# Two convolution taps in every softmax of the mixers, and none among the pooling products

### Which function is being tuned?

```python
def conv_branch(u, w_dw, b_dw, ln_g, ln_b, w_pw):
    a, gt = jnp.split(u, 2, axis=-1)
    z = a * jax.nn.sigmoid(gt)
    z = lax.conv_general_dilated(z, w_dw[:, None, :], window_strides=(1,),
                                 padding=((CONV_K - 1, 0),), ...)  + b_dw   # CONV_K = 31
    z = jax.nn.silu(layer_norm(z, ln_g, ln_b))
    return z @ w_pw

def diff_attention(q, k, v, lam, lam_init, subln_g, rel_bias):
        ...
        p = jax.nn.softmax(logits, axis=-1)
        p = p[:, :, 0] - lam_full * p[:, :, 1]
        return jnp.einsum('bhqk,bkhv->bqhv', p.astype(v.dtype), v)

def pool_branch(u, w_grp, scale, w_o):
    ...                                       # windowed means, 4 groups of 256 features
    y = jnp.einsum('bsgc,gcd->bsgd', pooled, w_grp).reshape(B, S, POOL_D) * scale
    return y @ w_o
```

### What was edited?

The 40 equal steps become 36 steps of three taps on two feature tiles. Two more taps on two feature tiles, four instructions, are put into each of the eight heads of a mixer, after VectorE's row maximum and ahead of its wait for the exponentials, as long as taps are left (a feature tile has 30 on VectorE). The spread of the 36 steps no longer counts the four pool_w units, so that no step falls behind one of them. The first tap of a pair of feature tiles, which ScalarE computes, is issued at an earlier convolution step, when at most eight taps of the pair before are left.

```diff
-CONV_PARTS = 10
-CONV_TAPS = (CONV_K - 1) // CONV_PARTS
+CONV_STEP, CONV_BESIDE = 3, 2
+CONV_STEPS = 36
...
-    def spread(main, slots, evac_first=lambda kind, k: False, late=False):
+    def spread(main, slots, evac_first=lambda kind, k: False, late=False, counts=lambda u: True):
-        n = sum(kind == "unit" for kind, _ in main)
+        n = sum(kind == "unit" and counts(k) for kind, k in main)
...
-            seen += step[0] == "unit"
+            seen += step[0] == "unit" and counts(step[1])
...
+        def conv_taps(steps_):
+            f, tap, before, begun = 0, 1, None, None
+            for kind, k in steps_:
+                if kind not in ("conv31", "softmax") or f == NF:
+                    continue
+                if kind == "conv31" and begun is None:
+                    k["begin"], begun = 0, 0
+                n = min(CONV_STEP if kind == "conv31" else CONV_BESIDE, CONV_K - tap)
+                if kind == "conv31" and CONV_K - tap <= 8 and begun == f and f + 2 < NF:
+                    k["begin"], begun = f + 2, f + 2
+                assert begun >= f
+                k["taps"] = dict(l=l, f=f, tap=tap, n=n, before=before)
+                before, tap = tap, tap + n
+                if tap == CONV_K:
+                    f, tap, before = f + 2, 1, None
+            assert f == NF
...
-        S.extend(spread(main + last[:half], conv(range(0, NF, 2))))
+        conv = [[("conv31", dict(l=l, begin=None, taps=None))] for _ in range(CONV_STEPS)]
+        main = spread(main + last[:half], conv, counts=lambda u: u["w"] != "pool_w")
+        conv_taps(main)
+        S.extend(main)
...
         def vec_softmax(k):
...
                 dve.wait_ge(sems["act_attn"], at("sink_exp", k["cfg"], k["i"]))
+            if k.get("taps"):
+                vec_taps(**k["taps"])
             dve.wait_ge(sems["act_attn"], at("exps", k["cfg"], k["i"]))
...
         def vec_conv31(k):
...
+            if k["taps"]:
+                vec_taps(**k["taps"])
+
+        def vec_taps(l, f, tap, n, before):
...
+            for j in range(tap, tap + n):
+                for g in (f, f + 1):
...
+                    dve.scalar_tensor_tensor(out=CV[:, g, :], in0=o_m["zp"][:, g, j:j + T], scalar=col(f"dw{l}", 8 * j + g), in1=CV[:, g, :], op0=ALU.mult, op1=ALU.add).then_inc(sems["vec_conv"], 1)
+                    added[g] = up("vec_conv", ("conv_part", l, g, tap))
```

More of the change, by code:

```diff
@@ L567, in merge_attention @@
             merge(1, 4, "attn_o", "a", False)
-        def conv(features):
-            return [[("conv31", dict(l=l, f=f, part=part))] for f in features for part in range(CONV_PARTS)]
+        def conv_taps(steps_):
[14 more added lines that the diff above has]
+            assert f == NF
         glu((0,))
@@ L1641, in act_conv31 @@
         def act_conv31(k):
-            if k["part"]:
+            if k["begin"] is None:
                 return
-            act.wait_ge(sems["vec_conv"], at("glu", k["l"], k["f"]))
-            for f in (k["f"], k["f"] + 1):
+            act.wait_ge(sems["vec_conv"], at("glu", k["l"], k["begin"]))
+            for f in (k["begin"], k["begin"] + 1):
                 act.activation(CV[:, f, :], o_m["zp"][:, f, 0:T], ACT.Identity, scale=col(f"dw{k['l']}", f), bias=col(f"dw_b{k['l']}", f)).then_inc(sems["act_conv"], 1)
@@ L2216, in vec_conv31 @@
         def vec_conv31(k):
-            l = k["l"]
-            pair = (k["f"], k["f"] + 1)
+            if k["taps"]:
+                vec_taps(**k["taps"])
+        def vec_taps(l, f, tap, n, before):
             added = {}
[L2221 to L2229, removed]
+            dve.wait_ge(sems["act_conv"], at("conv0", l, f + 1))
+            for j in range(tap, tap + n):
+                for g in (f, f + 1):
+                    if g in added:
+                        dve.wait_ge(sems["vec_conv"], added[g])
+                    elif before is not None:
+                        dve.wait_ge(sems["vec_conv"], at("conv_part", l, g, before))
+                    dve.scalar_tensor_tensor(out=CV[:, g, :], in0=o_m["zp"][:, g, j:j + T], scalar=col(f"dw{l}", 8 * j + g), in1=CV[:, g, :], op0=ALU.mult, op1=ALU.add).then_inc(sems["vec_conv"], 1)
+                    added[g] = up("vec_conv", ("conv_part", l, g, tap))
             mark(("conv", l), "vec_conv")
```

### What does the profiler show before the change?

How to read it: one execution, slowest core, us unless ns; L and a number is a source line. 1 busy time by engine, 2 the same in 40 slices (tenths; PEclk the granted TensorE clock), 3 DMA queues, 4 the chain that set the end, 5 groups by cost and what they waited for, 6 DMA issues and landing times.

```text
span 2295.5 us, 43647 instructions
## 1 busy us (share of the span) xinstructions
PE 2176.9 (95%) x17856; PEld 2113.9 (92%) x17856; DVE 1695.1 (74%) x2698; ACT 1191.0 (52%) x1886; POOL 102.5 (4%) x104
## 2 busy tenths in 40 slices
PE   7898889999999999998999999999999989999998
PEld 6887889999999999888998999999998889999998
DVE  7676789788666589888775675666699888666664
ACT  6465545676454454555564544544544465545443
POOL 1100000011001000000000010010000000000110
PEclk9998899999999999999999999999999999999999
DMA  9854558466766676334664566566765345644754
GB/s 313 267 161 134 165 184 257 149 189 193 225 191 198 192 215 191 110 121 146 193 203 121 173 202 192 175 203 189 220 185 151 124 129 154 223 156 123 209 181 132
DMA packets 401190, 415.62 MB, mean 181 GB/s; under 512 B 18526, under 2 KB 389632, under 8 KB 400353
## 3 DMA queue, kind: packets, MB, share of 16 engines
q1 hardware_dynamic: 389153, 390.25, 55.6%
q0 software_dynamic: 11840, 22.58, 3.3%
HBM read 408.51 MB, written 4.27 MB: 180 GB/s over the span
## 4 chain that ended last, share of the span: by engine, by line
PE 70%; DVE 19%; ACT 6%; issue 3%; DMA 1%; SPq 0%; DVEq 0%; ACTq 0%
PE gemm_ps L1022 46%; PE gemm_ps L1025 18%; DVE weights_lo L1722 6%; DVE x_res L2228 4%; ACT weights_hi L1274 1%; ACT e L1504 1%; DVE h_lo L1895 1%; DVE neg_max L1987 1%; PE misc_ps L1201 1%; DMA raw_weights<-in_xattn_kv_dram 1%; PE misc_ps L1164 1%; DVE mod_partial L1855 1%; DVE y L1931 1%; PE gemm_ps L1005 0%; PE misc_ps L948 0%
## 5 line engine op out<-in xcount | busy, mean ns | idle before, releaser
L1722 DVE TENSOR_TENSOR weights_lo<-raw_weights,weights_hi 128x1024 fp32r<-128x1024 f32 (+1 forms) x704 | 834.8, 1198 | 354.7 <-ACT weights_hi L1274 351.4
L1274 ACT CAST weights_hi<-raw_weights 128x1024 fp32r<-128x1024 f32 (+1 forms) x704 | 717.0, 1032 | 582.7 <-PE gemm_ps L1022 410.4
L1022 PE MATMUL gemm_ps<-h_hi,weights_hi 128*128 128x256 f32 x3280 | 930.5, 284 | 15.3 <-DVE weights_lo L1722 5.7
L1022 PE MATMUL gemm_ps<-h_lo,weights_hi 128*128 128x256 f32 x3280 | 915.1, 279 | 0.0
L1022 PE MATMUL gemm_ps<-h_hi,weights_lo 128*128 128x256 f32 x3280 | 914.9, 279 | 0.0
L1022 PEld LDWEIGHTS gemm_ps<-h_hi,weights_hi 128*128 128x128 f32 x3280 | 621.1, 189 | 26.0 <-issue 15.5
L1022 PEld LDWEIGHTS gemm_ps<-h_lo,weights_hi 128*128 128x128 f32 x3280 | 622.5, 190 | 3.0 <-issue 2.7
L1022 PEld LDWEIGHTS gemm_ps<-h_hi,weights_lo 128*128 128x128 f32 x3280 | 621.8, 190 | 0.0
L2228 DVE SCALAR_TENSOR_TENSOR x_res<-zp,param_cols,x_res 128x256 f32<-128x256 f32 x480 | 196.4, 474 | 0.0
L1025 PE MATMUL gemm_ps<-weights_hi,hidh 128*128 128x256 f32 x688 | 189.9, 276 | 0.0
L1025 PE MATMUL gemm_ps<-weights_hi,hidl 128*128 128x256 f32 x688 | 189.9, 276 | 0.0
(11 more groups left out here) (348 smaller groups left out, 3025.8 us busy)
## 6 DMA issues: line engine op xcount, KB each, us to landing
raw_weights<-in_ffn_w_dram SPq DMA_DIRECT2D x256, 512.0 KB, 4.3
raw_weights<-in_w_in_dram SPq DMA_DIRECT2D x200, 512.0 KB, 3.8
raw_weights<-in_w_mod_dram SPq DMA_DIRECT2D x48, 512.0 KB, 5.2
raw_weights<-in_w_up_dram SPq DMA_DIRECT2D x44, 512.0 KB, 4.7
raw_weights<-in_xattn_kv_dram SPq DMA_DIRECT2D x32, 512.0 KB, 5.4
raw_weights<-in_w_out_dram SPq DMA_DIRECT2D x24, 512.0 KB, 4.4
raw_weights<-in_w_down_dram SPq DMA_DIRECT2D x20, 512.0 KB, 5.0
raw_weights<-in_w_branch_dram SPq DMA_DIRECT2D x16, 512.0 KB, 4.6
```

The lines of the kernel that those rows point to most:

```text
L1022: mm = pe.matmul(ps[:, c, 0:T], w[:, m, kt, c * P:(c + 1) * P], x[:, f, :], start=start, stop=stop_)
L1274: act.copy(unit_of(WH, m % SPLIT, u), unit_of(RAWB, u["raw"] % RAW, u)).then_inc(sems["weights_rounded"], 1)
L1722: dve.tensor_tensor(unit_of(WL, m % SPLIT, u), unit_of(RAWB, u["raw"] % RAW, u), unit_of(WH, m % SPLIT, u), ALU.subtract).then_inc(sems["w ...
```

### How fast was the old version?

| | before |
|---|---|
| time, median of 3 runs | 2295.35 us (2289.95 to 2296.89) |
| the profiled execution's own time | 2297.28 us |
| its span | 2295.5 us |
| TensorE busy (PE) | 2176.9 us, 95% |
| VectorE busy (DVE) | 1695.1 us, 74% |
| ScalarE busy (ACT) | 1191.0 us, 52% |
| the 480 tap instructions (DVE, x_res<-zp,param_cols,x_res) | 196.4 us, 474 ns each |
| mean granted TensorE clock | 0.982 |

### Faster or slower?

The edit saved 0.71% of the run time.

The changed kernel takes 2278.64 us (median of four runs, 2278.17 to 2280.57). Beside it the kernel before took 2293.89 us (four runs, 2289.95 to 2296.89). The ratio is 0.9929, with a 95% interval of 0.9909 to 0.995: about 15 us faster, and inside the range.

The account below looks back on a forecast made before the run. The head stretch was taken as bound by VectorE with the exponentials in series. Per mixer, 9.9 us filled against 1.7 us added left some 8; 6 was taken, 12 in two mixers, giving 2283 us, between 2272 and 2293.

Parts of the forecast that it names:

- VectorE sets the pace in the stretch of the heads, with the exponentials in series: Stretch of the heads, 975 to 1050 us: VectorE busy 66.67 of 75 us bounds it with ScalarE's exponentials, not TensorE.
- four taps take about 1.65 us, fit into the wait and do not delay the softmax: In a head: four taps, about 1.65 us, fit VectorE's 1.79 us wait for the exponentials without making the softmax later.
- six heads would fill 9.9 us a mixer: Heads of a mixer: taps fill VectorE's wait for the exponentials in six heads, 9.9 us of its time.
- 1.7 us of steps would be added: Head stretch: 36 steps over 64 units instead of 40 over 68 put about 0.7 step more there, 1.7 us.
- 6 us would show: Per mixer: of some 8 us left, 6 us is taken as gain, since not all TensorE idle time goes.
- the stretch of the glu can win nothing: Glu part of a mixer, 850 to 900 us: no gain, as TensorE is busy all 50 us and VectorE keeps up.
- taking the taps away from the pooling products counts as nothing: Pooling products: shortens TensorE's 4.19 us idle stretch ahead of one, but the taps then stand at other units; counted as nothing.
- crowded units or late probabilities could make it slower: Units where TensorE is just fed, and transposes: half a microsecond in each of 16 heads, 2303 us; slower by over 0.3%, 0.08.

Follow-up runs that it names:

- the kernel with neither part: Changed kernel without taps in the heads and with 40 steps dealt out over all units, ScalarE's earlier first tap kept; 2294.36 us, 0.9987 of the kernel before.

### Why was the prediction right?

**The cause.** Most of the gain of 15 us (ratio 0.9929) comes from VectorE computing convolution taps while it would otherwise wait for ScalarE's exponentials. In the two traces that wait falls from 14.3 to 2.5 us a mixer, and the stretch of the heads (from the first head's reciprocal to the sum for the layer norm) takes 279.9 instead of 290.5 us in the two mixers, 10.6 less; 10.1 of these are idle time of TensorE that is gone. With the same taps in the same heads, but put behind the wait, the kernel took 1.0009 times the time before, and the stretch 295.8 us; with the taps inside the wait and the pooling products left as they were, 0.995, and 282.5 us. The traces do not tie the rest of the 15 us to the change.

**That VectorE sets the pace in the stretch of the heads, with the exponentials in series: right.** TensorE was idle there for 15.6 and 13.9 us in the two mixers of before, and the stretch shortened by 6.4 and 4.2 us when VectorE's wait was filled.

**That four taps take about 1.65 us, fit into the wait and do not delay the softmax: right.** They take 1.67 us, and VectorE then waits 0.2 us more.

**That six heads would fill 9.9 us a mixer, that 1.7 us of steps would be added, and that 6 us would show: about right, 12 us forecast in two mixers and 10.6 measured in the stretch that it spoke of.** All eight heads take in taps, one of them half as many, and their waits shrink by 11.8 us a mixer. The added work was under-counted: six tap instructions, one step of 2.46 us, left the stretch ahead of the heads (114 there before, 108 after), and not 0.7 of a step. What does not show is in part VectorE's wait for rounded weights, which grew from 17.8 to 20.2 us in the first mixer and from 17.3 to 22.7 in the second. Rounding waits for TensorE in turn: ScalarE's casts of the weights waited 65.9 us for it in the first mixer, in both kernels. That this is what limits VectorE once its own wait is filled is likely, but not shown. That the whole mixers come out at just 12.0 us less in the traces is luck: 3.6 us less ahead of the heads and 2.2 more behind them were not forecast.

**That the stretch of the glu can win nothing, since TensorE is busy all 50 us and VectorE keeps up: not refuted, though that part is 2.8 and 0.8 us shorter.** TensorE's idle time there fell by only 0.3 us in the two mixers together. The rest is how fast TensorE went through products of one form. Rows of the glu, start:end, length, then busy us (instructions) of TensorE, its weight loads, VectorE, ScalarE and GpSimd, the granted clock, and DMA; first the two mixers of the kernel before:

```profile
830.00:860.00 30.00, 30.00 (x257) 30.00 (x256) 29.18 (x51) 13.48 (x16) 0.00 (x0) 1.00 0.63 196
1662.00:1692.00 30.00, 30.00 (x268) 30.00 (x267) 29.33 (x52) 14.23 (x17) 0.00 (x0) 1.00 0.64 198
```

Then the first mixer of the changed kernel:

```profile
823.00:853.00 30.00, 30.00 (x267) 30.00 (x266) 29.82 (x53) 14.09 (x16) 0.00 (x0) 1.00 0.63 197
```

And both mixers of the kernel with the taps behind the wait:

```profile
824.00:854.00 30.00, 30.00 (x268) 30.00 (x267) 29.34 (x52) 14.23 (x17) 0.00 (x0) 1.00 0.65 199
1659.00:1689.00 30.00, 30.00 (x257) 30.00 (x257) 29.04 (x51) 13.63 (x16) 0.00 (x0) 1.00 0.63 195
```

In 30 us TensorE takes either 257 or 267 to 268 matmuls, at the same granted clock. The kernel before shows both, in two mixers with the same tap work, and so does the kernel with the taps behind the wait. In the first row every matmul starts 117 to 119 ns after the one before, in the second 112 to 114 ns, with no longer gap: these are not waits for VectorE, which would stand at the starts of units. So the shorter glu of the changed kernel's first mixer (TensorE busy for 99.78 instead of 103.30 us) cannot be put down to VectorE's work, and what selects the pace no run shows. What the tap work does decide there is TensorE's idle time: with all taps crowded into fewer units and none in the heads it was 3.3 and 2.8 us, in the kernel before 0 and 1.7, and with the taps in the heads and steps still among the pooling products, which leaves 102 instead of 114 tap instructions ahead of the heads, 0 and 0.

The Trainium skill, "Perfetto Trace Analysis", section "Identifying the Most-Contended Engine", says that a matmul's busy share is no good measure of how near TensorE is to its limit; this trace agrees, with 30.00 us busy of 30.00 for 257 matmuls and for 268.

**That taking the taps away from the pooling products counts as nothing: right, as far as the runs resolve it.** Alone it gave 1.0008 (0.9994 to 1.0022), though it cut TensorE's wait there from 4.19 to 2.06 us: work that leaves one unit of VectorE's queue is paid for at another. Against the kernel with neither part, at 0.9987 (0.9976 to 0.9998), it even lost some 4 us. Whether it adds something on top of the filled wait stays open: the intervals of the whole change (0.9909 to 0.995) and of the taps in the heads alone (0.993 to 0.997) overlap, and the first and middle parts of the mixers take 482.0 and 482.9 us.

**That crowded units or late probabilities could make it slower: not seen in the change.** The crowding exists, as TensorE's 3.3 us of idle time above show, but the taps that the heads take in more than pay for it.

### What carries over to other kernels?

Where an engine sets the pace and waits inside a short chain for another engine, put work of its own that depends on nothing in that chain ahead of the wait, cut to the length of the wait; the same work one place later, behind the wait, won nothing here. Moving work away from the unit where the other engine visibly idles did not help here, while the total on the pacing engine stayed. Before a few microseconds of a stretch are put down to a change, split them into the idle and the busy time of the engine that the stretch waits for, and look at the same stretch elsewhere in the same trace: here a difference of 3 us turned out to be one that the kernel before already shows between its own two mixers.

### What did the runs show of the hardware that was not expected?

TensorE can run the same matmuls at two paces, with no idle time and at a granted clock of 1.00 in both: one 128x256 product every 118 ns or every 113 ns, 4% apart, for tens of microseconds on end. The kernel before runs the glu of its first mixer at the slower pace and that of its second at the faster. In the second mixer of the changed kernel the pace changed from 113 to 118 ns at an idle gap of 0.7 us; in its first mixer a gap of the same length changed nothing. Part of the 7.2 us ahead of the first mixer, where the instructions are the same, is of this kind: 2599 matmuls follow at the slower pace there in the trace of before and 1685 in that of after, which at 4.5 ns each is an estimated 4 us.
